# Loading the next pair's keys and queries from GpSimd's DMA queue instead of SyncE's

**Profiler page.** The page is one execution under the profiler, slowest core; times in us unless marked ns, Lnnn a source line. Parts: engine busy times, 40 slices in busy tenths (PEclk is TensorE's granted clock), DMA queues, the critical chain, the costliest instruction groups (busy, mean ns, idle before and its releaser), DMA issues.

```text
span 1021.2 us, 21056 instructions; the slowest of 8 cores (1009.8 to 1021.2 us)
## 1 busy us (share of the span) xinstructions
PE 962.4 (94%) x8506; PEld 807.2 (79%) x8506; DVE 446.9 (44%) x1381; ACT 439.6 (43%) x980; POOL 177.1 (17%) x241
## 2 busy tenths in 40 slices
PE   4999999999999999999999999998999898886998
PEld 2888888888888888888887778997777776774786
DVE  3733232132331332312583441204677666666781
ACT  5533233232332323322584552314677666663430
POOL 0000000000000000000023333225465665520000
PEclk9999999999999999999999999999999999997999
DMA  8664453645534334344876665637788878777662
GB/s 240 188 158 132 132 155 86 162 106 149 182 95 140 114 98 155 98 127 131 251 253 205 205 230 155 178 104 238 229 231 210 239 223 229 189 203 204 182 204 72
DMA packets 131340, 175.66 MB, mean 172 GB/s; under 512 B 12075, under 2 KB 94571, under 8 KB 131244
## 3 DMA queue, kind: packets, MB, share of 16 engines
q1 hardware_dynamic: 124332, 153.35, 51.3%
q0 software_dynamic: 6912, 20.98, 6.9%
HBM read 123.52 MB, written 50.77 MB: 171 GB/s over the span
## 4 chain that ended last, share of the span: by engine, by line
PE 87%; DVE 5%; issue 3%; ACT 3%; DMA 2%; SPq 0%; DVEq 0%
PE p_ps L619 55%; PE a_ps_o L1477 8%; PE out_ps_y L1698 7%; PE a_ps_s L1438 6%; PE a_ps_t L1456 4%; PE p_ps_f L666 3%; PE p_ps_t L636 2%; PE p_ps_f L650 1%; DVE p_x_lo L920 1%; DMA p_stage<-w_in 1%; ACT p_x_hi L755 1%; DVE p_w_lo L970 1%; DMA p_x_t<-x_t 1%; PE p_ps_f L678 1%; PE out_ps_t L1689 1%
## 5 line engine op out<-in xcount | busy, mean ns | idle before, releaser
L619 PE MATMUL p_ps<-p_w_hi,p_x_hi 128*128 128x512 f32 (+1 forms) x1016 | 369.9, 364 | 14.2 <-DVE p_w_lo L970 12.9
L619 PE MATMUL p_ps<-p_w_lo,p_x_hi 128*128 128x512 f32 (+1 forms) x1016 | 363.3, 358 | 0.0
L619 PE MATMUL p_ps<-p_w_hi,p_x_lo 128*128 128x512 f32 (+1 forms) x1016 | 363.3, 358 | 0.0
L619 PEld LDWEIGHTS p_ps<-p_w_hi,p_x_hi 128*128 128x128 f32 x1016 | 192.4, 189 | 47.2 <-issue 17.6
L619 PEld LDWEIGHTS p_ps<-p_w_hi,p_x_lo 128*128 128x128 f32 x1016 | 192.3, 189 | 28.8
L619 PEld LDWEIGHTS p_ps<-p_w_lo,p_x_hi 128*128 128x128 f32 x1016 | 192.6, 190 | 26.0
L1501 ACT ACTIVATE a_p<-a_p,a_o 128x192 f32<-128x192 f32 (+1 forms) x276 | 102.2, 440 | 39.3 <-DVE a_o L1547 38.6
L933 DVE TENSOR_REDUCE p_sums<-p_head_rows 128x12 f32<-128x768 f32 x30 | 28.6, 953 | 188.7 <-ACT p_head_rows L768 188.4
L768 ACT ACTIVATE p_head_rows<-p_ps 128x512 f32<-128x512 f32 (+1 forms) x58 | 28.5, 491 | 187.1 <-PE p_ps L619 187.1
L920 DVE TENSOR_TENSOR p_x_lo<-p_x_t,p_x_hi 128x1024 fp32r<-128x1024 f32 x39 | 47.7, 1222 | 135.7 <-ACT p_x_hi L755 135.5
L412 POOL DMA_DIRECT2D p_f_rows<-scratch_u x32 | 16.4, 522 | 505.7 <-DVE p_w_lo L970 491.8
(11 more groups left out here) (141 smaller groups left out, 1162.8 us busy)
## 6 DMA issues: line engine op xcount, KB each, us to landing
p_x_t<-x_t SPq DMA_DIRECT2D x39, 512.0 KB, 4.7
p_x_rows<-x_rows SPq DMA_DIRECT2D x39, 512.0 KB, 5.5
p_stage<-w_in SPq DMA_DIRECT2D x18, 512.0 KB, 7.1
a_k<-scratch_k SPq DMA_DIRECT2D x24, 360.0 KB, 7.6
scratch_k<-p_head_rows SPq DMA_DIRECT2D x22, 384.0 KB, 3.1
scratch_g<-p_g_out POOLq DMA_DIRECT2D x32, 256.0 KB, 3.2
a_v_low<-scratch_v SPq DMA_DIRECT2D x12, 520.0 KB
out_o<-scratch_o SPq DMA_DIRECT2D x12, 396.0 KB, 6.9
```

Of the source, the lines that this page charges most:

```text
L619: ins = pe.matmul(bank(c, j)[:, 0:WIDTH[c]], a[s][:, k, :], b[c][:, k, :], start=(k == 0 and n == 0), stop=(k == KC - 1 and n == 2))
```

**Timings so far.**

- median time of two runs: 1024.04 us
- profiled execution: its time, span of its slowest core: 1023.16 us, 1021.2 us
- spans of the eight cores: 1009.8 to 1021.2 us
- TensorE busy over the span: 962.4 us (94%)
- VectorE, ScalarE, GpSimd busy: 446.9 us (44%), 439.6 us (43%), 177.1 us (17%)
- SyncE's DMA queue (q1): 153.35 MB, 51.3% of the 16 DMA engines' span
- GpSimd's DMA queue (q0): 20.98 MB, 6.9% of the 16 DMA engines' span

**Computes.**

```python
PATTERNS = ((128, 1), (512, 4), (2048, 16))

def encoder_layer(x, norm_g, w_in, q_g, k_g, rel_bias, w_four, w_out):
    h = rmsnorm(x, norm_g)
    proj = h @ w_in                                  # D_MODEL 1024, float32
    q, k, v, g_attn, u, g_four = jnp.split(proj, [...], axis=-1)
    q, k = rmsnorm(q heads, q_g), rmsnorm(k heads, k_g)      # 12 heads of 64
    for window, dil in PATTERNS:                     # keys at distances dil, 2 dil, ... window/2
        o, l = dilated_window_attention(q, k, v, rel_bias, window, dil)
        outs.append(o); lses.append(l)
    wts = jax.nn.softmax(jnp.stack(lses), axis=0)
    attn = jnp.einsum('pbsh,pbshd->bshd', wts, jnp.stack(outs)) * jax.nn.silu(g_attn)
    mixed = jnp.fft.fftn(uf, axes=(1, 3), norm="ortho").real
    four = jnp.einsum('bsgc,gce->bsge', mixed, w_four) * jax.nn.silu(g_four)
    return x + jnp.concatenate([attn, four], axis=-1) @ w_out
```

**Patch.** The five loads that fetch the keys and queries of pairs 1 to 5 are issued by GpSimd instead of SyncE. GpSimd issues them behind the packing and the bias of the pair's last group (`d == 2`), query tile first, then four parts of the keys. They have semaphores of their own; pair 0 is still loaded by SyncE. SyncE's order is otherwise the same.

```diff
         @block.sync
-            def load_queries(pair):
-                sp.dma_start(q_t[pair % 2][:], dram["q"][:, pair, :]).then_inc(q_in[pair % 2], 16)
...
             for pair in range(PAIRS):
-                if pair + 1 < PAIRS:
-                    if pair:
-                        sp.wait_ge(scored, pair * PAIR_STEPS)
-                    load_queries(pair + 1)
-                else:
+                if pair + 1 == PAIRS:
                     for d in range(n_d):
                         sp.wait_ge(stored[d], 16 * n_stores[d] * pair)
                     load_first_tile(0)
-                if pair + 1 < PAIRS:
-                    for d in range(1, n_d):
-                        sp.wait_ge(packed[d], pair + 1)
-                    sp.wait_ge(scored, pair * PAIR_STEPS + GROUP_STEPS)
-                    load_keys(pair + 1)
...
         @block.gpsimd
+            def load_next(pair):
+                if pair > 1:
+                    pool.wait_ge(scored, (pair - 1) * PAIR_STEPS)
+                pool.dma_start(q_t[pair % 2][:], dram["q"][:, pair, :]).then_inc(next_q_in[pair % 2], 16)
+                pool.wait_ge(scored, (pair - 1) * PAIR_STEPS + GROUP_STEPS)
+                for d in range(1, n_d):
+                    pool.wait_ge(packed[d], pair)
+                n = WIN // KEY_PARTS
+                for i in range(KEY_PARTS):
+                    pool.dma_start(k_t[:, i * n:(i + 1) * n], dram["k"][:, pair, i * n:(i + 1) * n]).then_inc(next_k_in[i % 2], 16)
+
             for pair in range(PAIRS):
                 for d in range(n_d):
                     if pair or d == 2:
                         pack(pair, d)
                         fill_bias(pair, d)
+                    if d == 2 and pair + 1 < PAIRS:
+                        load_next(pair + 1)
                     k = W_AT.get(pair * n_d + d - W_LAG)
                     if k is not None:
                         split_w_out(k)
```

More of the change, by code:

```diff
@@ L1156, in attention, with wait_keys, wait_queries @@
     v_in, stored, raw_in, bias_done = ([S(f"{n}{i}") for i in range(n_d)] for n in ("v_in", "stored", "raw_in", "bias_done"))
-    tail_copied = S("tail_copied")
+    tail_copied, next_k_in, next_q_in = S("tail_copied"), two("next_k_in"), two("next_q_in")
+    def wait_keys(engine, pair):
+        for landed in next_k_in if pair else k_in:
+            engine.wait_ge(landed, 8 * KEY_PARTS * max(pair, 1))
+    def wait_queries(engine, pair):
+        if pair:
+            engine.wait_ge(next_q_in[pair % 2], 16 * ((pair + 1) // 2))
+        else:
+            engine.wait_ge(q_in[0], 16)
     w_in, w_hi_done, w_lo_done = two("w_in"), S("w_hi_done"), S("w_lo_done")
@@ L1335, in pack @@
                 if d == 0:
-                    pool.wait_ge(q_in[pair % 2], 16 * (pair // 2 + 1))
+                    wait_queries(pool, pair)
                 if pair:
@@ L1349, in pack @@
                 else:
-                    for landed in k_in:
-                        pool.wait_ge(landed, 8 * KEY_PARTS * (pair + 1))
+                    wait_keys(pool, pair)
                     pool.tensor_copy(k_4[:].rearrange("p r (j s) -> p r j s", s=4), k_t[:].rearrange("p (s r j) -> p r j s", s=4, r=4)[
@@ L1420, in score @@
                 if q % PAIR_STEPS == 0:
-                    for landed in k_in:
-                        pe.wait_ge(landed, 8 * KEY_PARTS * (pair + 1))
-                    pe.wait_ge(q_in[b], 16 * (pair // 2 + 1))
+                    wait_keys(pe, pair)
+                    wait_queries(pe, pair)
                 if q % PAIR_STEPS < GROUP_STEPS:
```

**Effect.** Slower: a run takes 0.84% more time than it did.

The kernel after takes 1032.49 us (median), the kernel before 1024.04 us: a ratio of 1.0084, 95% interval 1.0067 to 1.0102, so it is slower by some 8.5 us. In some executions of every kernel here the cores of one die show a lower granted clock and the time is up to some 11 per cent longer; ratios leave these out, and where such a run would distort a median, undisturbed runs are given one by one.

The account below looks back on a forecast made before the run. The prediction took TensorE to set the pace in the attention, busy 30.81 of 33 us. With no term sure to lie on the path and 0 to 3 us for late keys, it gave 1025 us, range 1020 to 1032.

Parts of the forecast that it names:

- a late key of up to 0.6 us at a boundary: Attention, five pair boundaries: with DMA 83% busy, keys might land late for TensorE's first score, 0 to 3 us in all.
- the prediction's own longest landing: Next pair's keys in the attention: at 773.6 us by the longest landing seen, 771 by the median; first read at 773.68.
- GpSimd first waits for the last group's bias line and adds it: Before GpSimd's issues at the pair boundary: bias wait and addition until 760.62 us; the five issues end near 763.5.
- the forecast of 0.52 to 0.6 us each: GpSimd's five load issues per pair: some 0.52 to 0.6 us each, some 3 us more per pair, within its idle time.
- the moved loads would still be there in time: Attention: keys land at or just before the first score; queries land near 768 us, packed by 770, read at 773.68.
- nothing is gained beyond a slightly earlier bias load: SyncE's queue in the attention: it loses 3.84 us of issues per pair, but no TensorE wait hangs on that.
- no term sure to lie on the path: Sum over the attention: no certain cost or gain, only possible late keys at five boundaries, 0 to 3 us in all.
- The strongest way to the other side: Attention boundaries: two queues stretch key landing to 15 us, five stalls of about 5 us, 1049 us; slower by over 2%: 0.05.

**Why the prediction was wrong.**

The main cause: issued from GpSimd, behind the bias addition of the pair's last group, the next pair's keys start several us later (at the boundary from pair 1 to pair 2 at 762.0 instead of 756.1 us, as means of the eight cores). They leave the DMA engines half idle just before (0.43 busy from 758 to 762 us, against 0.93, as means of the eight cores), then load them fully together with what SyncE asks for at the end of the pair's first group, and the bias lines of the next pair's second group (dilation 4) land 14.6 us after their issue instead of 8.1 us. GpSimd's bias and VectorE's addition to the scores wait for those lines: VectorE 8.6 us a core instead of 1.0 us, against 7.6 us that the attention became longer. That the two differences agree so closely is in part luck: two kernels of the same time differed by some 3 us in the attention of their traces. With the issues on GpSimd moved ahead of the bias addition, the landing was 8.3 us again and the ratio fell from 1.0084 to 1.0032; with all loads left on SyncE's queue but started as late as in the change, the landing was 15.1 us and two runs took 1032.96 and 1039.93 us, where the kernel before took 1021.84 to 1029.05 us beside them, though SyncE's wait there also held back the loads behind the keys; with the queries alone moved to GpSimd, the ratio was 1.0001. What the 0.3 per cent are that remain with the issues ahead of the bias addition stays open.

Point by point:

- That the kernel would be slightly slower, by less than 2%, was forecast: 1025 us, in a range of 1020 to 1032 us. The measured 1032.49 us lies just above it, and the loss, put at 0 to 3 us, was 8.5 us. The one price in the sum, a late key of up to 0.6 us at a boundary, was worked out from no row: by the prediction's own longest landing the keys were there at 773.6 us, ahead of the score at 773.68 us. No score waited for a key.
- That GpSimd first waits for the last group's bias line and adds it, and that the keys start behind it, was right: the start was forecast at some 761 us and came at 763.21 us on the slowest core. The five issues took 0.55 and 2.14 us, in line with the forecast of 0.52 to 0.6 us each.
- That the moved loads would still be there in time was right. Keys landed in 8.9 us (median), no score waited for them on any core, and GpSimd's packing only on two (2.7 and 3.9 us); the queries held GpSimd's packing up by 5.6 us in all on the slowest core, where it was 4.6 us before. With the queries alone moved it was 21 to 28 us a core, and the ratio was still 1.0001.
- The step that failed is "nothing is gained beyond a slightly earlier bias load" together with "no term sure to lie on the path". The sum followed the loads that were moved, and asked when they would be late. It put at nothing the loads that were not moved. SyncE, free of the keys, asked for the bias lines no earlier (at the first boundary at 728.4 us, 728.0 us before, as means of the cores), and those of the second group went out when the DMA engines were full: 17.3 us to land at the worst. In the profile before, GpSimd's wait for the bias lines (`a_raw`) was the largest wait of the stage, 71.1 us, and in 17% of the second groups VectorE's addition began within 0.5 us of the end of GpSimd's bias; for pairs 1 to 5 that bias was ready 1.1 to 3.6 us ahead of its first use (means of the cores). So little lead was left on that path, and it was not in the sum; in its place the runs showed VectorE waiting 8.6 us a core for it.
- The strongest way to the other side, two queues that stretch the landing of the keys to 15 us and stall TensorE by 5 us at each boundary, named the right place, DMA engines that are 83% busy, with the wrong victim and the wrong mechanism. The longest landing of a key was 13.2 us on any core, and it was the bias lines that came late. Second queue or not, the landing of these follows the start of the keys.

The Trainium skill's page "Trainium Kernel Development and Optimization", section Key Constraints, says that DMAs issued from SyncE, ScalarE and GpSimd run on the same 16 DMA engines and interleave, and that issuing from several engines saves the issue time alone. The traces agree: with the late start the second group's bias lines landed 14.6 us behind their issue with the keys on GpSimd's queue and 15.1 us with them on SyncE's.

**What to carry to other kernels.**

A load that moves to another engine's queue takes on the place of that engine's program: read where it will start, and what the DMA engines carry from the old start to the new one. Then cost the loads that stay, those with the least lead above all, and not only the one that moves; here small loads with 1 to 4 us of lead paid for a large one that came at the wrong time. The DMA engines, 83% busy on average in this stage, still had a slot that was worth keeping, and the earlier start of the keys filled it.

**What was not expected of the hardware.**

Some of SyncE's own issues became several times longer. SyncE's issues for `a_v_high` in the kernel after (ns min/median/max):

```profile
L1234 SPq DMA_DIRECT2D a_v_high<-scratch_v x18: 411/490/4441, 699.9 to 887.0; - x18
```

The median of 490 ns hardly differs from before (465 ns), but the longest took 4441 ns, against 1490 ns before; on the eight cores 28 of 144 took over 1.5 us, against 2 of 144. What stands behind such an issue in SyncE's order goes out later. Busy DMA engines alone do not explain it: in stretches at 0.98 to 0.99 busy such an issue took 3.72 us after, at 778.28 us, and 0.69 us before, at 764.21 us. The cause stays open.

The granted clock fell in one place where TensorE had waited. In the kernel after it was busy for 2.35 of 4 us from 754 to 758 us, and in the next stretch, 758 to 762 us, the granted clock was 0.61, a mixture of its two levels of 1.2 and 2.4 GHz. Not every wait was followed by a fall: from 778 to 782 us TensorE was busy for 1.94 of 4 us, and the granted clock was 1.00 there and in the next stretch. Over a whole span it matters little: the mean of the eight cores' granted clocks is 0.984 before and 0.983 after.
